# Eight modulation panels move into the retention heads, summed there by VectorE

**Trace summary.** How to read it: one execution, slowest core, us unless ns; L and a number is a source line. 1 busy time by engine, 2 the same in 40 slices (tenths; PEclk the granted TensorE clock), 3 DMA queues, 4 the chain that set the end, 5 groups by cost and what they waited for, 6 DMA issues and landing times. The chain is left out here.

```text
span 1469.5 us, 18391 instructions
## 1 busy us (share of the span) xinstructions
PE 1385.7 (94%) x6853; PEld 747.8 (51%) x6853; DVE 745.7 (51%) x1860; ACT 306.0 (21%) x697; POOL 93.1 (6%) x102
## 2 busy tenths in 40 slices
PE   5998998999989999999999999999998999999995
PEld 2335544544466444556666666446443447464442
DVE  1154364654537544666676666216643656156434
ACT  2104404110252001611111111013001206141011
POOL 0000011000220001000000000010000210110003
PEclk9999999999999999999999999999999999999998
DMA  9988986899698996735556555257999941038994
GB/s 377 405 338 341 420 319 261 339 424 421 260 396 328 424 423 239 266 126 166 168 183 185 167 166 210 81 206 279 405 422 401 400 146 65 29 144 337 422 422 178
DMA packets 122181, 414.56 MB, mean 282 GB/s; under 512 B 7184, under 2 KB 63344, under 8 KB 86512
## 3 DMA queue, kind: packets, MB, share of 16 engines
q1 hardware_dynamic: 106720, 374.92, 65.6%
q10 hardware_dynamic: 11920, 25.94, 4.6%
q0 software_dynamic: 3456, 12.58, 2.4%
HBM read 391.89 MB, written 21.53 MB: 281 GB/s over the span
## 5 line engine op out<-in xcount | busy, mean ns | idle before, releaser
L1271 PE MATMUL bank<-gate_up_weights,hT_gathered 128*64 128x512 f32 (+1 forms) x1280 | 255.1, 593 | 9.2 <-DMA gate_up_weights<-in_gate_up_halves 9.2
L1075 PE MATMUL bank<-panel,hT 128*128 128x512 f32 x384 | 168.1, 597 | 3.2 <-DMA panel<-in_ret_w_in 2.3
L1271 PEld LDWEIGHTS bank<-gate_up_weights,hT_gathered 128*64 128x64 f32 (+1 forms) x1280 | 81.5, 131 | 175.3 <-issue 165.6
L1285 PE MATMUL bank<-down_weights,actT 128*64 128x512 f32 (+1 forms) x640 | 131.5, 598 | 2.1 <-ACT actT L2635 2.1
L1794 DVE SCALAR_TENSOR_TENSOR ada_sums<-panel,cond_columns,ada_sums 128x384 f32<-128x384 f32 x224 | 121.1, 610 | 0.0
L1075 PEld LDWEIGHTS bank<-panel,hT 128*128 128x128 f32 x384 | 73.4, 192 | 92.7 <-issue 88.6
L2629 ACT ACTIVATE silu<-bank 128x256 f32<-128x256 f32 x36 | 13.8, 383 | 396.7 <-PE bank L1271 396.7
L1258 PE MATMUL bank<-P,h_hi 128*128 128x256 f32 (+1 forms) x480 | 88.9, 294 | 2.1 <-DVE P L2075 2.1
L728 PE MATMUL bank<-panel,oT 128*128 128x512 f32 x192 | 84.3, 595 | 1.3 <-ACT oT L2476 0.7
L1258 PEld LDWEIGHTS bank<-P,h_hi 128*128 128x128 f32 x480 | 68.5, 193 | 29.7 <-issue 22.7
L1258 PE MATMUL bank<-P,h_lo 128*128 128x256 f32 (+1 forms) x480 | 83.4, 283 | 0.0
(11 more groups left out here) (407 smaller groups left out, 1852.0 us busy)
## 6 DMA issues: line engine op xcount, KB each, us to landing
gate_up_weights<-in_gate_up_halves SPq DMA_DIRECT2D x134, 1024.0 KB, 15.2
down_weights<-in_down_rows SPq DMA_DIRECT2D x67, 1024.0 KB, 15.9
panel<-in_ada_panels SPq DMA_DIRECT2D x54, 1024.0 KB
panel<-in_w_ada SPq DMA_DIRECT2D x16, 1536.0 KB
ada_panel_third<-in_ada_panels SPq DMA_DIRECT2D x18, 1024.0 KB
y_by_slot<-y_rows ACTq DMA_DIRECT2D x32, 512.0 KB, 8.1
panel<-in_ret_w_in SPq DMA_DIRECT2D x16, 1024.0 KB
panel<-in_attn_w_qkv SPq DMA_DIRECT2D x5, 2048.0 KB
```

What stands on the lines that cost most here:

```text
L1075: last = PE.matmul(ps[t][:], hT[:, k, t * 128:(t + 1) * 128], panel[f % 2][:, k, :], start=k == 0, stop=k == KD - 1)
L1271: last = PE.matmul(ps[2][width * s:width * s + width, :], hT_of(k)[:, width * s:width * s + width], gu_ring[w][:, 2 * k // KD, :, k % (KD ...
L1285: last = PE.matmul(ps[6 + half][width * s:width * s + width, :], actT[:, c, width * s:width * s + width], dn_ring[w][:, c, half * 512:half ...
```

**Starting point.**

| what | value |
|---|---|
| span of the profiled execution | 1469.5 us |
| TensorE busy (share of the span) | 1385.7 us (94%) |
| VectorE busy | 745.7 us (51%) |
| mean granted TensorE clock | 0.990 |
| 147 to 184 us (attention of layer 0): TensorE busy, DMA | 34.13 of 37 us, 420 GB/s |
| 735 to 772 us (retention): TensorE, VectorE busy, clock, DMA | 37.00, 25.84 of 37 us, 1.00, 181 GB/s |
| 588 to 625 us (start of retention): TensorE busy, clock | 33.81 of 37 us, 0.95 |

**Computes.**

```python
def _adaln(cond, w, b):
    m = jax.nn.silu(cond) @ w + b
    return jnp.split(m, 6, axis=-1)

for i in range(DEPTH):
    mp = _adaln(c_ctx[None, None, :], w_ada[i], b_ada[i])
    ms = _adaln(c[:, None, :], w_ada[i], b_ada[i])
    hp = _modulate(_rmsnorm(xp, norm1[i]), mp[0], mp[1])
    ...                                  # mixer: yp, ys
    xp = xp + mp[2] * yp
    hp = _modulate(_rmsnorm(xp, norm2[i]), mp[3], mp[4])
    xp = xp + mp[5] * _moe(hp, *moe_args)
    ...                                  # the same for xs with ms
```

**Modification.** Layer 2's panels 4 to 11 (its modulation vectors 2 to 5) leave the attention of layer 0 and the pooling of layer 1. Head h of the retention loads panel 4 + h as two halves of 1 MB into the buffers of the two gates, and VectorE sums it in 16 operations over 128 x 512: four after the state update, twelve after the head's result is done and before the remaining terms of layer 3. The pile grows from 192 to 320 columns. Layer 2's last four vectors are finished at the end of the retention, and its gate rows are transposed, stored to DRAM and broadcast back during the output projection; layer 1's last row no longer does this.

```diff
-    STATIC_ADA = 3 * WIDE_P
-    WOVEN = STATIC_ADA - 5
+    STATIC_ADA = 2 * WIDE_P + 4
+    WOVEN = 2 * WIDE_P
-    STACKS = ((0, 2), (2, FIRST_ADA), (FIRST_ADA, WIDE_P), (WIDE_P, 2 * WIDE_P), (2 * WIDE_P, WOVEN), (WOVEN, STATIC_ADA))
-    woven = ((15, 16), (17, 18), (19,), (20, 21), (22,), (23,), (24,), (25,))
+    STACKS = ((0, 2), (2, FIRST_ADA), (FIRST_ADA, WIDE_P), (WIDE_P, WOVEN), (WOVEN, STATIC_ADA))
+    woven = ((15,), (16,), (17,), (18,), (), (), (), ())
+    MODS_READY = ((2, 3), (4, 4), (5, 6), (7, 7))
+    PILE = ADA_H + 128
+    own_half = [b[:].rearrange("p a (k g n) -> p (a k) g n", g=4, n=128) for b in (gate_bc, moe_gate)]
...
                     for j in range(2):
                         sp.wait_ge(sem("ada_summed"), 32 * h + 16 * j + 16)
                         load_ret_ada(l + 1, j, 2 * h + j + 2)
+                    for half in range(2):
+                        sp.wait_ge(sem("own_summed"), 16 * h + 8 * half + 8)
+                        load_own_half(l, h + 5, half)
                 for s in range(f + 2 * RH, f + n):
                     load_next(s)
                 sp.wait_ge(sem("ada_summed"), 32 * RH)
                 load_row(sp, l, 0, 0, 1)
+                load_gates(l)
...
     def pe_ret_product(pe, h, last_head):
         pe.wait_ge(sem("ada_summed"), 32 * h + 32)
+        pe.wait_ge(sem("own_summed"), 16 * h + 16)
         pe.wait_ge(sem("ret_hot"), h + 1)
         for o in range(2):
             for g in range(4):
-                last = PE.matmul(ada_pile[32 * g:32 * g + 32, :], hot_at[:, o, :], ada_sum[:, o, g * ADA_H:(g + 1) * ADA_H],
+                last = PE.matmul(ada_pile[32 * g:32 * g + 32, :], hot_at[:, o, :], ada_sum[:, o, g, :],
...
+            def own_terms(h, lo, hi):
+                for i in range(lo, hi):
+                    k, o = divmod(i, 2)
+                    src, out = own_half[k // 4][:, k % 4], ada_sum[:, o, :, ADA_H:PILE]
+                    if k == 0:
+                        last = V.tensor_scalar(out, src, cond[:, k, 30 + o:31 + o], None, ALU.mult)
+                    else:
+                        dve.wait_ge(sem("own_summed"), 16 * h + i - 1)
+                        last = V.scalar_tensor_tensor(out, src, cond[:, k, 30 + o:31 + o], out, ALU.mult, ALU.add)
+                    last.then_inc(sem("own_summed"), 1)
...
                     .then_inc(sem("ret_mid"), 1)
+                dve.wait_ge(sem("own_landed0"), 16 * h + 16)
+                own_terms(h, 0, 4)
...
                 V.tensor_tensor(rof[:], rof[:], rg[:], ALU.mult).then_inc(sem("ret_y"), 1)
+                dve.wait_ge(sem("own_landed1"), 16 * h + 16)
+                own_terms(h, 4, 16)
                 panel_terms(h, 10, 16)
                 dve.wait_ge(sem("ret_ada_landed1"), 48 * h + 48)
                 panel_terms(h, 16, 32)
             step.leave(RH)
             collect_pile(l + 1)
+            finish_mods(l, (2, 3, 4, 5), MODS_READY[l][1])
```

More of the change, by code:

```diff
@@ L166, in build_trunk @@
     moe_gate = keep("moe_gate", [2, D])
+    pm_at = top[0]
     Pm = keep("P", [TILES, 2 * SLOTS], R)
@@ L210, in build_trunk @@
     assert tmp_end <= tmp_at + size([2, 512])
-    (rqkv, rg, rkd, rqf, rqb, rST, rs0, rs1, rso, rof, kret), _ = region(
+    (rqkv, rg, rkd, rqf, rqb, rST, rs0, rs1, rso, rof, kret, rsm), _ = region(
         ("ret_qkv_sb", [TILES, 512]), ("ret_gate", [TILES, RV]), ("ret_k_decayed", [4, RK]),
@@ L214, in build_trunk @@
         ("ret_state_in", [2, RV]), ("ret_state_mid", [2, RV]), ("ret_state_out", [2, RV]),
-        ("ret_o", [TILES, RV]), ("k_ret_sb", [6 * 128 + 2]), start=mix0)
-    (rsm,), _ = region(("ret_small", [192]), start=small_at)
+        ("ret_o", [TILES, RV]), ("k_ret_sb", [6 * 128 + 2]), ("ret_small", [192]), start=mix0)
     rq, rk, rv = rqkv[:, :, 0:RK], rqkv[:, :, RK:2 * RK], rqkv[:, :, 2 * RK:512]
@@ L501, in load_ret_ada, with load_own_half @@
             sp.dma_start(d, a).then_inc(sem(f"ret_ada_landed{j}"), 48)
+        def load_own_half(l, i, half):
+            src = A["ada_panels"][l, i, half] if isinstance(i, int) else A["ada_panels"][l, ds(i, 1), half].rearrange("o p c -> (o p) c")
+            sp.dma_start(own_half[half][:], src.rearrange("p (k g n) -> p k g n", g=4, n=128)).then_inc(sem(f"own_landed{half}"), 16)
         sp.dma_start(vecs[0:96, 0, :], A["vectors"]).then_inc(sem("const_landed"), 16)
@@ L545, in _ @@
                 sp.wait_ge(sem("unit_sum"), 2 * TILES * (l - 1) + 2)
-                load_gates(l)
+                for half in range(2):
+                    load_own_half(l, 4, half)
                 with sp.Fori(0, RH - 1) as h:
@@ L660, in pe_gate_bc @@
                 pe_broadcast(banks[2 * c + half], v, c, half).then_inc(sem("gate_ps"), 1)
-    ada_pile = ps[4][:, 0:ADA_H]
+    ada_pile = ps[4][:, 0:PILE]
     strip, hot_at = kret[:, 0:63], kret[:, 64:128].rearrange("p (o w) -> p o w", o=2)
-    (ada_sum,), sum_end = region(("ada_sums", [2, 2 * ADA_N]), start=small_at + size([192]))
+    (ada_sum,), sum_end = region(("ada_sums", [2, 4, PILE]), start=pm_at)
     assert sum_end <= base
@@ L686, in pe_ret_columns @@
                              start=True, stop=True)
+        last = PE.matmul(ps[7][:, 128:128 + 64], mpan[:, ADA_H:PILE], ident.rearrange("p (g r) -> p g r", g=4)[:, :, 0:2 * RH],
+                         start=True, stop=True)
         last.then_inc(sem("ada_col"), 1)
@@ L843, in pe_attention @@
                 scores(h + 2)
-            if l == 0 and h == 6:
-                pe_static_columns(pe, 3)
-            if l == 0 and h != 6:
+            if l == 0 and woven[h]:
                 pe_static_product(pe, woven[h][0])
@@ L849, in pe_attention @@
                 turn_probs(h + 1)
-            if l == 0 and len(woven[h]) > 1:
-                pe_static_product(pe, woven[h][1])
             outputs(h)
-            if l == 0 and h == 6:
-                pe_static_product(pe, woven[h][0])
         for i in range(3, 5):
@@ L867, in pe_attention @@
         if l == 0:
-            pe_static_columns(pe, 4)
+            pe_static_columns(pe, 3)
     late_qT = lambda h: oT[:, 4 + h, :] if h < 4 else qT[:, h, :]
@@ L1055, in pe_pool @@
                 last.then_inc(sem("proj_done"), 1)
-        pe_static_columns(pe, 5)
+        pe_static_columns(pe, 4)
         pe_turn(pe, 2 * l + 1, 0)
@@ L1133, in pe_retention @@
         project_qkv(0, True)
-        PE.matmul(ada_pile.rearrange("p (k w) -> p k w", k=KD), ident, cond[:, :, 0:ADA_H // KD], start=True, stop=False)
+        PE.matmul(ada_pile[:, 0:30 * KD].rearrange("p (k w) -> p k w", k=KD), ident, cond[:, :, 0:30], start=True, stop=False)
+        PE.matmul(ada_pile[:, 30 * KD:PILE].rearrange("p (k w) -> p k w", k=KD), ident, cond[:, :, 0:PILE // KD - 30], start=False, stop=False)
         project_gate(0)
@@ L1149, in output @@
                     pe_turn(pe, 2 * l + 1, 0)
+                elif (half, part, t) == (1, 0, 1):
+                    pe.wait_ge(sem("mods_ready"), MODS_READY[l][1])
+                    pe_gate_rows(6)
                 for k in range(8):
@@ L1171, in pe_retention, with pe_gate_rows @@
         output(1, 1)
+    def pe_gate_rows(bank):
+        for i in range(4):
+            v = (2, 5)[i // 2]
+            last = PE.transpose(ps[bank][0:KD, i * 128:(i + 1) * 128], mods[:, v * KD:(v + 1) * KD, i % 2], ident)
+        last.then_inc(sem("vectors_ps"), 1)
     def pe_route(pe, l):
@@ L1329, in pe_row @@
         if last_row:
[L1330 to L1335, removed]
+            if l == 2:
+                pe.wait_ge(sem("mods_ready"), MODS_READY[l + 1][0])
+                pe_gate_rows(5)
             pe.wait_ge(sem("units_known"), l + 1)
@@ L1416, in _ @@
             pe.wait_ge(sem("unit_PT_sb"), l + 1)
-            if 1 <= l < depth - 1:
+            if l == 2:
                 pe.wait_ge(sem("vT_sb"), l + 1)
@@ L1477, in collect_pile @@
                                        .unsqueeze(3).broadcast_to([128, 2, RH, 2]), ALU.add)
+            own = slice(2 * KD, 6 * KD)
+            last = V.tensor_tensor(mraw[:, l - 1, own, :].rearrange("p (h g) o -> p g h o", g=4),
+                                   ps[7][:, 128:192].rearrange("p (g h o) -> p g h o", g=4, o=2),
+                                   biasT[:, 48 * (l - 1) + 2 * KD:48 * (l - 1) + 6 * KD].rearrange("p (h g) -> p g h", g=4)
+                                   .unsqueeze(3).broadcast_to([128, 4, RH, 2]), ALU.add)
             last.then_inc(sem("ada_mod"), 1)
@@ L1560, in residual @@
                 evacuate(l, 1, 0)
-                collect(5)
+                collect(4)
             else:
@@ L1644, in attention @@
                     normalise(h + 1)
-                if l == 0 and h == 6:
-                    collect(3)
                 if h + 2 < HEADS:
@@ L1788, in panel_terms @@
                     j, k, o = i // 16, i % 16 // 2, i % 2
-                    src, out = panel[2 + j][:, k, 0:ADA_N], ada_sum[:, o, j * ADA_N:(j + 1) * ADA_N]
```

(30 more changed lines are left out.)

**Effect.** The edit cost 2.6% of the run time.

The changed kernel takes 1511.47 us (median of four runs, 1510.28 to 1515.33) against 1473.61 us of the kernel before: 1.026 times as long, with a 95% interval of 1.0234 to 1.0285. The profiled executions span 1508.3 and 1469.5 us.

A forecast was written before the change was run, and what follows sets the result against it. TensorE was taken to set the pace in the retention heads, with VectorE close behind. Eight heads at 6.4 us cost 51 us, less 15 us saved: 36 us over 1474 us, predicting 1508 us, range 1492 to 1520.

The forecast's parts named there:

- The wait: Retention heads: twelve operations before the product take 8.0 us against 3.6 us of VectorE slack; TensorE waits 4.4 us per head.
- The price of an operation: New VectorE operations in the retention heads: 0.67 us each, from 9.36 us for 14 in the first mixer.
- the four early operations: Retention heads: four of the 16 new operations fall into VectorE's 3.65 us wait for the head's outputs, costing nothing.
- The clock: TensorE in the retention heads: so long an idle wait lowers its clock, costing 1.7 us more per head.
- The wider pile: Retention heads: the 320-column pile adds perhaps 0.3 us per head.
- The gain: First two layers: eight panels at 1.9 us and one transpose round removed, part returning as attention waits; 15 us altogether.
- The easier transfers: Transfers leave a crowded stage for one with room: worth a microsecond or two, within the 15 us saved.
- The gate rows: End of the retention: the new rows are stored and fetched while the output projection runs; no cost was counted.
- The sum: Whole kernel: 51 us of cost minus 15 us saved gives 36 us over 1474 us.
- The other side: Retention heads: VectorE fits the terms into its other waits, TensorE never stops, time 1459 us; chance of faster 0.05.

**Why the prediction was right.**

The measured time of 1511.47 us lies in the predicted range, and the main cause was foreseen: VectorE's twelve new operations behind each head's result outlast its slack, TensorE waits 4.3 us for them in every head, 34.5 us in all, and runs at a lower clock after the wait. With these twelve left out, and the loads and the wider pile kept, a head went from 45.6 us to 39.10 us, and the retention stretch from 413.4 to 363.1 us (360.1 before the change).

- **The wait.** The prediction took 3.6 us of slack off 8.0 us of operations, and forecast 4.4 us in each of eight heads. Measured were 34.5 us in eight waits, at most 4.32 each. The price of an operation, 0.67 us, came from the same operation in the first mixer; in the heads eight of them took 5.38 us. With six of the twelve left out, the wait was 0.54 us. That the four early operations cost nothing held too: with them alone TensorE never waited for the sums.
- **The clock.** It forecast 1.7 us a head from one stretch that had started after 2.32 us of idling. The mean head is 45.6 us, of which 39.1 are there without the twelve operations and 4.3 are the wait; 2.2 us are left. This mean hides two sizes: behind waits that were all 4.31 or 4.32 us long, four of seven heads lost 1.6 to 1.7 us, as forecast, and three lost 3.0; why is not shown. The forecast had no row of a wait this long, so that its figure came out in four heads is partly luck. In a head of the longer kind the profile shows a granted clock of 0.50 in the first 2.5 us after the wait and 0.78 in the next 8. With filler multiplications in place of the idling, the product behind it took 1.28 us instead of 2.36, at full clock. The Trainium skill says as much under "TensorE: Matmul & The Clock Gate", "HAM oscillation — how this bites in real kernels": a wait for data between blocks of multiplications lets the clock fall to half, again at each turn of the loop. The trace agrees: this product lost 1.08 us in five of the eight heads and 0.55 in three.
- **The wider pile.** It forecast 0.3 us a head; with the twelve operations left out it was 0.43.
- **The gain.** It forecast 15 us in the first two layers from eight panels at 1.9 us; measured were 16.3 us up to the first projection of the retention. As forecast, some came back in the attention heads that lost their products: TensorE's waits for the softmax there went from 0.7 to 3.0 us. The easier transfers gave what was forecast, a microsecond or two: the waits for modulation panels went from 2.4 to 0.7 us.
- **The gate rows.** Their store and fetch were said to be hidden behind the output projection. VectorE's first residual term now starts at 1008.89 us, 21 us after the pile's columns instead of 1 us, and TensorE does not stop for it. Everything behind the pile's columns is 1.8 us longer. The transposes of these rows take 0.6 us of it; 24 small multiplications in the routing of the tokens take 4.49 us in place of 2.82, at a granted clock of 0.61 where it was 1.00, and why the clock fell there is not shown; the last layer is 0.7 us shorter.
- **The sum.** 51 us of cost were forecast and 53.3 measured in the retention stretch; 15 us of gain and 16.3; 36 in all, and 38.8 between the two profiled spans. The terms that came out low are the clock and the pile, by 0.6 us a head together. Waits, clock and pile make 55.1 us over the eight heads; 1.8 us of them are given back ahead of the first wait, where a wait of 2.6 us followed by half clock became one of 2.0 us followed by full clock. That gain was not forecast, and it hides part of the miss.
- **The other side.** The prediction named 1459 us for the case that VectorE finds room for all terms in its other waits. Without the twelve operations the kernel took 1455.64 us (with somewhat fewer experts to load), so that estimate of the gain alone was near. The case did not come about: in VectorE's program the twelve stand behind the head's result and in front of the product's last terms, and only the four early ones moved into another wait.
- **What it did not see.** The transfers of the moved panel are a second limit close behind the first. The last loads of a turn are all issued when VectorE ends: 1.5 MB for layer 3, 2 MB of the moved panel, 2 MB for the next projection. In the changed kernel nobody waits for them inside the heads, and changing their order left the time at 1513.07 us. With the clock held by the filler, TensorE waited 4.9 us for projection panels inside the heads, and the kernel took 1501.74 us where 1490 us were forecast for the clock alone; with the projection panel put first, VectorE waited 12.1 us for the moved panel instead, and the kernel took 1499.11 us. The Trainium skill, "DMA: Bandwidth & Descriptors", "Queues, rings and completion order", says that each DMA engine takes the descriptors of one queue in their order. The trace agrees: whichever of the two is issued behind the other is the late one. A third order was not tried: VectorE is done with the first half of the moved panel at 811.3 us in one head of the changed kernel, but the load that refills that buffer is issued at 828.7, because SyncE's program waits for layer 3's sums first.

**What to carry to other kernels.**

Before work goes to an engine that looks half idle, find the one point in the loop where the pacing engine waits for it, and compare the added work in front of that point with the slack there: an engine 70% busy had 3.6 us left at that point in a head of 38.67. Add what the wait does to TensorE's clock, here on average half of the wait again. And look at what is issued at the same moment, for it may be the limit that shows once the first is gone.

**What was not expected of the hardware.**

A wait of 4.3 us costs TensorE 1.6 to 3.0 us more in slow multiplications behind it, 2.2 on average. A wait of 2.0 us in the first head, the same in the changed kernel and in its variants, did not always cost the same: in the changed kernel the granted clock is 1.00 over the 12 us around it, in the kernel without the twelve operations 0.86. Filling the wait with multiplications whose result nobody reads shortened the retention stretch from 413.4 to 403.8 us; the two kernels' times are 1511.47 and 1501.74 us, with intervals that just meet (1.0234 to 1.0285 and 1.0138 to 1.0234 times the kernel before).
